# A hybrid decoder block with product-key experts: the gathered u rows are dealt 96, 24 and 8 to three stages, in place of 64, 48 and 16

**Profile.** The page is one execution under the profiler, slowest core; times in us unless marked ns, Lnnn a source line. Parts: engine busy times, 40 slices in busy tenths (PEclk is TensorE's granted clock), DMA queues, the critical chain, the costliest instruction groups (busy, mean ns, idle before and its releaser), DMA issues. The chain is left out here.

```text
span 1992.5 us, 31997 instructions
## 1 busy us (share of the span) xinstructions
PE 1818.7 (91%) x11421; PEld 1599.1 (80%) x11421; DVE 1363.5 (68%) x2846; ACT 710.7 (36%) x1059; POOL 784.8 (39%) x443
## 2 busy tenths in 40 slices
PE   1898988887998699999998999988999999999997
PEld 1576677776887587999998999987999888888886
DVE  5896434443331467887785999986687888777776
ACT  2433222223331523333333444433333333333333
POOL 1333321112443233877774333542355444333330
PEclk8999987777999799999998999998999999999999
DMA  9364100002221222988886899997789999989883
GB/s 329 119 215 166 43 2 0 0 0 80 91 103 63 106 85 89 310 287 290 287 287 198 268 306 306 307 336 268 260 323 324 355 367 367 331 322 322 320 321 122
DMA packets 178661, 432.20 MB, mean 217 GB/s; under 512 B 15752, under 2 KB 91656, under 8 KB 178464
## 3 DMA queue, kind: packets, MB, share of 16 engines
q1 hardware_dynamic: 126176, 274.52, 40.6%
q0 software_dynamic: 36864, 134.23, 19.2%
q10 hardware_dynamic: 15552, 22.55, 3.0%
HBM read 383.54 MB, written 47.71 MB: 216 GB/s over the span
## 5 line engine op out<-in xcount | busy, mean ns | idle before, releaser
L190 POOL DMA_INDIRECT own_rows<-in_peer_v_dram,own_row x128 | 213.4, 1668 | 329.9 <-DVE y_own L1833 311.5
L190 POOL DMA_INDIRECT own_rows<-in_u_rows_dram,own_row x128 | 180.0, 1407 | 229.2 <-DVE own_rows L1546 167.3
L1329 POOL TENSOR_TENSOR piece_lo<-v_tile,piece_hi 128x1024 fp32r<-128x1024 f32 x84 | 202.0, 2405 | 152.3 <-ACT piece_hi L1259 152.2
L1190 PE MATMUL bank<-h_hi,piece_hi 128*128 128x384 f32 (+1 forms) x672 | 237.8, 354 | 9.4 <-DVE h_lo L1435 6.3
L1190 PE MATMUL bank<-h_lo,piece_hi 128*128 128x384 f32 (+1 forms) x672 | 235.7, 351 | 0.0
L1190 PE MATMUL bank<-h_hi,piece_lo 128*128 128x384 f32 (+1 forms) x672 | 235.5, 351 | 0.0
L1743 PE MATMUL bank<-v_hi,coef_lo 128*128 128x512 f32 x512 | 199.7, 390 | 0.0
L1743 PE MATMUL bank<-v_lo,coef_hi 128*128 128x512 f32 x512 | 199.6, 390 | 0.0
L1743 PE MATMUL bank<-v_hi,coef_hi 128*128 128x512 f32 x512 | 199.2, 389 | 0.3 <-DVE coef_lo L1818 0.3
L1259 ACT ACTIVATE piece_hi<-v_tile 128x1024 fp32r<-128x1024 f32 x84 | 89.3, 1063 | 251.2 <-PE bank L1190 149.3
L1818 DVE TENSOR_TENSOR v_lo<-v_tile,v_hi 128x1024 fp32r<-128x1024 f32 x128 | 156.4, 1222 | 24.8 <-ACT v_hi L1774 22.8
(11 more groups left out here) (412 smaller groups left out, 4368.5 us busy)
## 6 DMA issues: line engine op xcount, KB each, us to landing
v_tile<-in_peer_v_dram SPq DMA_DIRECT2D x128, 512.0 KB
v_tile<-in_peer_u_dram SPq DMA_DIRECT2D x68, 512.0 KB
ada<-in_w_ada_dram SPq DMA_DIRECT2D x48, 512.0 KB, 5.0
gate_scratch<-gate_block SPq DMA_DIRECT2D x48, 512.0 KB
gate_tiles<-gate_scratch SPq DMA_DIRECT2D x32, 768.0 KB
gelu_scratch<-gelu_early ACTq DMA_DIRECT2D x104, 192.0 KB
gelu<-gelu_scratch SPq DMA_DIRECT2D x104, 192.0 KB
u_early<-in_peer_u_dram SPq DMA_DIRECT2D x36, 512.0 KB, 5.6
```

Of the source, the lines that this page charges most:

```text
L190: pool.indirect_dma_start(own_rows[:, n % R], None, tables[n // NS], bass.IndirectOffsetOnAxis(ap=own_row[:, n % NS:n % NS + 1], axis=0)). ...
L1190: last = nc.tensor.matmul(out, ww[:, n % HR, k, :], x[:, k, 0:nt], start=(k == 0 and m == 0), stop=(k == KT - 1 and m == 2))
L1329: nc.gpsimd.tensor_tensor(w_lo[:, n % HR], w[:, n % WR], w_hi[:, n % HR].bitcast(F32), ALU.subtract).then_inc(lo_ready, 1)
```

**Old kernel.**

| | us or share |
|---|---|
| median of 3 runs | 1990.82 |
| profiled execution: time, span | 1994.34, 1992.5 |
| TensorE (PE) busy | 1818.7 (91%) |
| VectorE (DVE) busy | 1363.5 (68%) |
| ScalarE (ACT) busy | 710.7 (36%) |
| GpSimd (POOL) busy | 784.8 (39%) |
| dots in the retrieval stage, first and last start | 803.7 and 1061.1 |
| dots in the gate stage, first and last start | 1092.8 and 1336.2 |
| dots in the expert stage, first and last start | 1361.9 and 1417.4 |

**Reference program.**

```python
def expert_block(args):          # one block of 128 tokens
    hb, ib, gb = args            # hidden rows, 128 expert indices per token, 128 gates per token
    u = jnp.take(u_tab, ib, axis=0)
    act = jax.nn.gelu(jnp.einsum('btd,bted->bte', hb, u), approximate=False)
    vv = jnp.take(v_tab, ib, axis=0)
    return jnp.einsum('bte,bted->btd', gb * act, vv)
```

**Change tried.**

`DOT_HEAD` is the number of dots in one head of the retrieval, `DOT_ITER` that in one iteration of the gate stage. 8 heads and 6 iterations make 64 and 48 dots before, 96 and 24 after. The first 8 tiles of the expert stage take the rest: 16 before, 8 after. In the retrieval `topk` calls its argument 8 times a head; each call did one dot before and does one or two in turn after. In the gate stage each of the 8 units ended in a dot before; after, every second one does. The fetches follow the same counts, since their loops are written in these constants (in the retrieval, one fetch ahead of each `rest` before, one or two after).

```diff
-DOT_HEAD, DOT_ITER = 8, 8
+DOT_HEAD, DOT_ITER = 12, 4
 U_DONE = PH * DOT_HEAD + NR * DOT_ITER
 OWN_GELU = 8
...
     if p < OWN_GELU:
-        return 2
+        return 1
...
-                    topk(VB, h, DENSE, dot)
+                    def dots(at):
+                        for i in range(at * DOT_HEAD // 8, (at + 1) * DOT_HEAD // 8):
+                            dot(i)
+
+                    topk(VB, h, DENSE, dots)
```

**Forecast.** The prediction took VectorE to bound the gate stage with TensorE close behind, and TensorE to bound the expert stage and retrieval. Terms of -12, -2 and +5 us summed to -9 us: 1982 us, in a range of 1968 to 2003.

**Effect.** Change in run time: +0.43%.

The kernel became slower: 2000.45 us (median of 6 runs, 1998.64 to 2001.92) against 1991.65 us for the kernel before beside it (6 runs, 1990.07 to 1993.84). The ratio is 1.0043, with a 95% interval of 1.003 to 1.0056: less than half a percent, but clear of the noise. The profiled execution took 2001.92 us, with a span of 2000.1 us.

A forecast was written before the change was run, and what follows sets the result against it.

The forecast's parts named there:

- The gate stage: Gate stage: 24 dots of 1.2 us leave VectorE; only TensorE's idle 4.2%, or 10 us, can be had, taken as 12.
- The end of the gate stage: End of the gate stage: half the fetches go, so its transfers should land about 2 us sooner.
- The expert stage: Expert stage: 8 dots go, but TensorE is already full with VectorE at two thirds, so nothing is gained.
- The retrieval: Retrieval: VectorE 31.6 and GpSimd 30.3 us a head stay under TensorE's 34; transfer stalls add 5 us over 8 heads.
- a DMA share of 1.05: Retrieval: four more rows in 34 us ask for about 353 GB/s, by proportion share 1.05, so some stalls reach TensorE.
- The forecast's own way to a slower time: Retrieval becomes bound by transfers or GpSimd, each head growing 3 us or more, ending near 2002 us; chance of slower 0.22.

**Why the prediction was wrong.**

The change moved 32 dots of gathered rows (VectorE's product of a row with the hidden row) from the gate stage and the expert stage to the retrieval. With each dot goes a fetch, which GpSimd issues in the same stream as its low parts, the subtraction that TensorE needs for each tile. The forecast was 1982 us, 9 us faster, made up of -12 us in the gate stage, -2 us at its end, nothing in the expert stage and +5 us in the retrieval; measured were 2000.45 us against 1991.65 us. That lies within the range that was given, 1968 to 2003 us, but on the other side of the kernel before.

- **The gate stage: right.** The forecast took TensorE's idle 4.2% as what a lighter VectorE can give back, 10 to 12 us. The stage with its end went from 263.3 to 251.9 us, and TensorE is full in it after (100.00 of 100 us). With this part alone, 8 dots a head left in the retrieval and the other 40 in the expert stage, the kernel took 1982.48 us against 1992.34 us (ratio 0.9944, 0.9927 to 0.996).
- **The end of the gate stage: missed, small.** Two us were to be had from transfers that land sooner. From the last gate matmul's weights to the expert stage's first were 13.2 us before (1340.4 to 1353.6) and 13.1 us after (1348.7 to 1361.8).
- **The expert stage: right.** 638.9 us before, 638.3 after.
- **The retrieval: this step failed.** Forecast +5 us, measured +22.1 us (412.7 to 434.8). The step compared sums: VectorE 31.6 us a head, GpSimd 30.3 us, both under TensorE's 34 us, and put its +5 us down to transfers past their limit. That GpSimd stays clear of TensorE is what failed, and two things were missing from it.

First, GpSimd's sum left out what stands between its operations. Each fetch has 0.16 or 0.30 us of issue ahead of it. Two low parts and three fetches take 8.35 us in the timeline, 4.18 us a tile, where TensorE takes 4.16 us. Eight tiles are 33.4 us, not 30.3: of the 3.7 us a head that the sum left free, 0.6 us remain. The profile before the change showed how little there was to spend. In 200 us of the retrieval the low parts waited 38.4 us in 47 times for ScalarE, 0.82 us each, or about 6.5 us a head; four more fetches, each with its record of 0.96 us and 0.30 us of issue, take 5.0 us of it. By either working 0.6 to 1.5 us a head are left, against a hold of about 4 us.

Second, a sum says nothing on when. A fetch goes into a ring of four buffers and has to wait until a dot frees one, and GpSimd does its work in order, so the low part behind a waiting fetch waits as well. At the end of each head VectorE ends no dot for 8.7 us. At 8 rows a head GpSimd asks for two buffers in that time, at 12 for three, and with rows 6.4 us on their way the ring of four runs full (a working by these numbers; no run changed the depth of the ring). GpSimd is then held for 3.8 to 4.6 us, at the end of each of seven heads, where the kernel before had at most 0.2 us, and TensorE waits for the low part: 11.8 us in all at or just behind these places, and 4.0 us near the start of the first head. The latter isn't the change's alone: with 8 dots a head in the retrieval 3.6 us stood there in one trace and none in another.

**The main cause of the slower time** is this hold in an engine with next to no slack. With the same 12 dots a head put at 12 places of about equal distance, three of them in the stretch that had none, and no work taken away, the holds fell from 22.6 to 3.3 us in 200 us, the retrieval took 414.3 us, as long as with 8 dots a head (412.7 and 414.7 us), and the kernel 1981.07 us, 0.9934 (0.9914 to 0.9954) of the kernel before. The forecast had stood at 0.9956. With the dots left where they were and half of GpSimd's low parts taken out, it took 1981.81 us (one run) and the retrieval 416.7 us, although GpSimd was held for longer (65.8 us in 200).

**VectorE was not full.** With dots over half the channels, so that it had as much to do a head as before the change (26.4 us), the retrieval still took 425.7 us and the kernel 1996.15 us (one run), and each head had its hold.

**The transfers were not at their limit.** The forecast worked out a DMA share of 1.05 by proportion and took stalls of TensorE from it. With the dots spread the DMA engines moved 352 GB/s at a share of 0.98 between 850 and 1050 us, and TensorE was busy for all of it. With half of each dense tile loaded, and so 276 GB/s, the retrieval still took 425.6 us and the kernel 1990.90 us (one run). The time to landing is likely to play a part: that kernel's rows landed in 5.7 us in place of 6.4, and its holds were shorter, 2.5 to 3.7 us.

**ScalarE was not the way.** It waits in its own stream for VectorE's top-k to free the scores, 15.2 us in 200 us after the change and 0.5 before. With half of the low parts taken out it waited 24.2 us, and TensorE was busy for 198.82 of 200 us.

The forecast's own way to a slower time, near 2002 us, named the transfers or GpSimd, and GpSimd by longer fetches (1.6 us or more); they stayed at 0.957 us. Its figure came near the measured time by another mechanism, which is luck.

A part of the loss is the clock. After one stall of 2.92 us the matmuls started 0.32 us apart in place of 0.173 us, and eleven of them took 1.6 us more. The granted clock tells the same: from 958 to 962 us it is 0.65, a mean of a stretch at 1.2 GHz and one at 2.4 GHz, and 1.00 before the stall and after:

```profile
945.00:954.00 9.00, 9.00 (x54) 9.00 (x53) 8.85 (x26) 2.88 (x4) 4.10 (x4) 1.00 0.93 343
954.00:958.00 4.00, 1.08 (x5) 0.79 (x4) 4.00 (x13) 1.44 (x2) 3.82 (x3) 0.92 0.57 190
958.00:962.00 4.00, 4.00 (x18) 4.00 (x17) 3.80 (x19) 0.00 (x0) 3.69 (x3) 0.65 0.89 318
962.00:966.00 4.00, 4.00 (x29) 4.00 (x28) 3.75 (x13) 1.86 (x3) 3.66 (x4) 1.00 0.85 305
```

Not each stall did this. Those of 4.00, 2.92, 2.20 and 2.17 us were followed by such matmuls, those of 1.40, 1.22, 0.96, 0.59 and 0.37 us were not. Between 850 and 1050 us TensorE ran 1094 matmuls in place of 1177; at 0.173 us the missing 83 are an estimated 14.4 us, of which 8.8 us were waits, so about 5.6 us are left for the slower matmuls.

How a fetch is read matters here too. GpSimd's record of one is 0.96 us long, but the row landed 6.4 us (median) after its issue. The Trainium skill, Perfetto Trace Analysis, section DMA Instruction — SWDGE (GPSIMD), states that the profiler's end of such an instruction is the end of descriptor generation, and not of the data's movement. The trace agrees as far as it goes: the landing came more than 5 us behind the record's end. The Trainium skill, DMA: Bandwidth & Descriptors, section Anatomy of one DMA — SWDGE (gpsimd) path, fits 2.0 us plus the bytes at 436 GB/s for one transfer, by which 512 KB would take an estimated 3.2 us; here, among transfers of 326 GB/s, it took 6.4 us, and the measurement decides.

**What to carry to other kernels.**

Before moving work onto a stream that feeds the bottleneck, add up that stream from start to start in the timeline, issue gaps and all, or read its slack from the waits that it has now; here a sum of durations missed 3 us of 33. Then look at when the buffers of a ring come free: an engine that works in order and waits for a buffer holds all that stands behind it. So compare the longest stretch without a release with the depth of the ring less the rows in flight; that comparison fits the two kernels here and was not tried on another ring. Where a hold threatens, spread the releases: here the same work, spread, went from +0.4% to -0.7% against the kernel before.

**What the runs showed of the hardware.**

- The DMA share is no linear measure of what is left. In the retrieval the DMA engines moved 288 GB/s at a share of 0.86 in the kernel before and 352 GB/s at 0.98 with the dots spread (both between 850 and 1050 us). By proportion 288 at 0.86 would end at 335 GB/s. With half of the low parts taken out it was 348 GB/s at 0.92.
- A stall of 2.92 us of TensorE cost about 1.6 us more in matmuls at the lower clock; after stalls of 0.37 to 1.40 us the matmuls were 0.173 us apart again from the second on.
- The time from a fetch's issue to its landing went with the traffic, though not by it alone: medians of 5.7 us at 276 GB/s, 6.4 at 326, 6.7 at 352, and 7.2 at 348 with half of the low parts taken out.
- GpSimd's record of an indirect fetch was 957 to 959 ns long in the retrieval at 8 and at 12 fetches a head. In the gate stage its mean was 2091 ns with a dot in each unit and 1683 ns with one in every second; why it is longer there was not tried.
